# An encoder block on eight cores: down-weight slots lent one by one, token pieces taken for several units, memory products moved between passes

**Trace summary.** The page is one execution under the profiler, slowest core; times in us unless marked ns, Lnnn a source line. Parts: engine busy times, 40 slices in busy tenths (PEclk is TensorE's granted clock), DMA queues, the critical chain, the costliest instruction groups (busy, mean ns, idle before and its releaser), DMA issues.

```text
span 3453.4 us, 47305 instructions; the slowest of 8 cores (3440.3 to 3453.4 us)
## 1 busy us (share of the span) xinstructions
PE 3233.7 (94%) x16198; PEld 1607.5 (47%) x16498; DVE 2152.6 (62%) x3156; ACT 850.4 (25%) x1545; POOL 386.7 (11%) x727
## 2 busy tenths in 40 slices
PE   6999999999987999999999998998999999999996
PEld 2444444445454444444444575764444444444442
DVE  6766767664683566656574536367577576675647
ACT  3111120202541112121212534344551211112022
POOL 0010101111102011111111100000011111011111
PEclk8999999999999999999999999999999999999998
DMA  6464645656858675756657543333234545354447
GB/s 154 80 106 81 110 76 94 111 108 120 196 116 152 111 135 92 128 97 111 116 89 125 103 78 55 53 62 83 58 86 74 95 78 103 67 98 84 77 78 172
DMA packets 164952, 346.56 MB, mean 100 GB/s; under 512 B 34544, under 2 KB 56304, under 8 KB 163952
## 3 DMA queue, kind: packets, MB, share of 16 engines
q0 software_dynamic: 104496, 283.88, 47.6%
q1 hardware_dynamic: 60224, 59.65, 6.0%
HBM read 594.79 MB, written 24.12 MB: 179 GB/s over the span
## 4 chain that ended last, share of the span: by engine, by line
PE 80%; DVE 9%; DMA 5%; issue 4%; ACT 1%; DVEq 0%; SPq 0%; POOL 0%; another core or an unknown queue 0%; ACTq 0%; POOLq 0%
PE ps L1006 38%; PE ps L955 15%; PE ps L922 6%; PE ps L885 5%; PE ps L1132 4%; PE ps L893 3%; DMA wdq<-w1q 2%; PE ps L877 1%; PE ps L1189 1%; PE ps L1208 1%; PE ps L846 1%; PE ps L813 1%; DMA wfm<-wcv 1%; DVE HB L1620 1%; PE ps L1151 1%
## 5 line engine op out<-in xcount | busy, mean ns | idle before, releaser
L1843 DVE TENSOR_TENSOR sgf<-ps,sgf 128x512 f32<-128x512 f32 x360 | 245.5, 688 | 478.9 <-ACT sgf L1357 396.9
L1357 ACT COPY sgf<-ps 128x512 f32<-128x512 f32 x360 | 210.0, 586 | 1277.5 <-PE ps L1006 1264.3
L1650 DVE SCALAR_TENSOR_TENSOR HB<-ps,HB 128x1024 f32<-128x1024 f32 x336 | 406.4, 1219 | 103.6 <-PE ps L955 101.6
L1006 PE MATMUL ps<-XA,wfm 128*128 128x512 bf16 x1878 | 421.6, 379 | 6.7 <-DVE HB L1620 4.5
L1006 PEld LDWEIGHTS ps<-XA,wfm 128*128 128x128 bf16 x1920 | 187.6, 98 | 228.0 <-issue 6.3
L955 PE MATMUL ps<-actq,wdq 128*128 128x512 bf16 x1130 | 272.1, 383 | 1.1
L922 PE MATMUL ps<-actq,wdq 128*128 128x512 bf16 x1127 | 253.7, 384 | 19.6 <-DMA wdq<-w1q 10.4
L885 PE MATMUL ps<-XB,wfm 128*128 128x512 bf16 x750 | 187.5, 402 | 55.1 <-DVE XB L1557 28.3
L1394 ACT ACTIVATE sgf<-sgf 128x512 f32<-128x512 f32 x180 | 113.7, 632 | 428.6 <-DVE sgf L1843 428.6
L1006 PE MATMUL ps<-tx,wfm 128*128 128x512 bf16 x933 | 215.2, 379 | 1.4
L922 PEld LDWEIGHTS ps<-actq,wdq 128*128 128x128 bf16 x1152 | 113.3, 99 | 158.9 <-issue 28.3
(11 more groups left out here) (232 smaller groups left out, 4762.6 us busy)
## 6 DMA issues: line engine op xcount, KB each, us to landing
wfm<-w1gu POOLq DMA_DIRECT2D x176, 512.0 KB, 7.8
wdq<-w1q POOLq DMA_DIRECT2D x176, 256.0 KB, 7.0
wfm<-w2gu POOLq DMA_DIRECT2D x88, 512.0 KB, 6.4
wdq<-w2q POOLq DMA_DIRECT2D x104, 256.0 KB, 6.0
wfm<-winqk POOLq DMA_DIRECT2D x32, 512.0 KB, 5.7
HB<-xT_oth SPq DMA_DIRECT2D x32, 256.0 KB, 11.0
HB<-xT_own SPq DMA_DIRECT2D x32, 256.0 KB, 10.2
wfm<-winv POOLq DMA_DIRECT2D x16, 512.0 KB, 5.4
```

Of the source, the lines that this page charges most:

```text
L1006: ins = nc.tensor.matmul(ps[:], wt[:, at, :], rhs, start=i in (1, 2, 5) and k == 0, stop=k == 7, skip_group_check=True)
L1357: nc.scalar.copy(out=slot(i, part, q)[:], in_=PS[bank_of['a', p, part, q]][:]).then_inc(act_done.h, act_done.up(('snap', p, i, part, q)))
L1650: V.scalar_tensor_tensor(out=HB[:, oc:oc + 2, hs(col)], in0=PSA[:, b:b + 2, :], scalar=0.5, in1=HB[:, oc:oc + 2, hs(col)], op0=ALU.mult, o ...
L1843: V.tensor_tensor(out=at[:], in0=PS[bank_of[b, p, part, q]][:], in1=at[:], op=ALU.add).then_inc(dve_done.h, dve_done.up(('add', p, which, ...
```

**Old kernel.**

| what | value |
|---|---|
| time, median of 3 runs | 3460.98 us (lowest 3458.08) |
| the profiled execution | 3454.42 us; span 3453.4 us |
| spans of the eight cores | 3440.3 to 3453.4 us |
| TensorE (PE) busy | 3233.7 us, 94% |
| VectorE (DVE) / ScalarE (ACT) busy | 2152.6 us, 62% / 850.4 us, 25% |
| chain that ended last | PE 80%, DVE 9%, DMA 5%, issue 4% |
| down tile `wdq<-w1q`, 256 KB | median 7.0 us from issue to landing |
| weight tile `wfm<-w1gu`, 512 KB | median 7.8 us from issue to landing |

**Computes.**

```python
def swiglu(x, w_gate, w_up, w_down):
    return (jax.nn.silu(x @ w_gate) * (x @ w_up)) @ w_down
...
    h = h + 0.5 * swiglu(rmsnorm(h, ffn1_norm[layer]),
                         ffn1_w_gate[layer], ffn1_w_up[layer], ffn1_w_down[layer])
    h = h + hybrid_mixer(rmsnorm(h, mix_norm[layer]), positions,
                         w_in[layer], pool_w[layer], pool_scale[layer], w_out[layer])
    h = h + memory_cross_attention(rmsnorm(h, cross_norm[layer]), rmsnorm(mem, mem_norm[layer]),
                                   w_cq[layer], w_ck[layer], w_cv[layer], w_co[layer])
    h = h + 0.5 * swiglu(rmsnorm(h, ffn2_norm[layer]),
                         ffn2_w_gate[layer], ffn2_w_up[layer], ffn2_w_down[layer])
return rmsnorm(h, final_norm)
```

**Change tried.** Down tiles beyond the third of a group now take the four shared slots in the order in which the scratch buffers come free, each waiting for its own last user, and the fourth tile is issued before the last weight tile of the group's last pair. Sixteen memory products (all of `ck`) are made in pass 0 and sixteen, not twenty, in pass 1's opening. That opening's first two down tiles are issued three weight tiles earlier. In pass 0's opening each token piece is used for two units at once in the first half and for three in the second (`outer`), with the norm between. The gain for pass 1's tokens moves from VectorE to ScalarE. In the attention the merges are spread one to a step.

```diff
 def open_steps(p):
     if p == 0:
+        first = [[(part, f) for part in ('gate', 'up')] for f in range(2)]
+        posts = [[('post', part, f, hf) for f in range(2) for part in ('gate', 'up')] for hf in range(2)]
         yield from [('in', 0, k) for k in range(KC)]
-        yield plain[0]
+        yield ('outer', 0, tuple(first[0]), 0, KC)
         yield from norm_steps(0)
-        yield from scales(0, range(4))
-        for i in range(4):
-            yield plain[1 + i]
-            yield from [('in', 1, 4 * i + k) for k in range(2)]
-            yield post[i]
-            yield from [('in', 1, 4 * i + 2 + k) for k in range(2)]
+        yield ('outer', 0, tuple(first[1]), 0, KC)
+        yield from weave([('in', 1, k) for k in range(KC)], posts[0])
+        yield ('outer', 1, tuple(first[0] + first[1][:1]), 0, KC)
+        yield ('outer', 1, tuple(first[1][1:]), 0, KC)
         yield from norm_steps(1)
-        held = scales(0, range(4, KC)) + scales(1, range(KC))
-        yield from weave([st for i in range(5, 16) for st in (plain[i], post[i - 1])] + [post[15]], held)
+        yield from plain[:2]
+        held = scales(0, range(KC)) + scales(1, range(KC))
+        later = posts[1] + [('post', part, f, hf) for f in (2, 3) for hf in range(2) for part in ('gate', 'up')]
+        yield from later[:4]
+        yield from plain[2:]
+        yield from weave(later[4:], held[:24])
+        yield from held[24:]
 ...
+            def outer(hf, units, lo, hi):
+
+                for k in range(lo, hi):
+                    for part, f in units:
+                        b = (4 * hf + 2 * f + (part == 'up')) % 7
+                        m = base + ring_at[p][2 * f + (part == 'up')]
+                        if k == 0:
+                            pe.wait_ge(w_in[m % NWFM], 16 * (m // NWFM + 1))
+                            open_bank((part, p, f, hf), b)
+                        pe.wait_ge(gained_by[name], gained_by[name].at(('xn', name, hf, k)))
+                        ins = nc.tensor.matmul(PS[b], WFM[m % NWFM][:, k, :], XN[name][:, k, hs(hf)],
+                                               start=k == 0, stop=k == KC - 1, skip_group_check=True)
 ...
 def folded(p, n):
-        first = 3 * (n - NF // 2 + 4)
-        return MEMORY_KV[first:first + 3] if first >= 0 else ()
+        first = 4 * (n - NF // 2 + 4)
+        return MEMORY_KV[first:first + 4] if first >= 0 else ()
 ...
-        if g == 0 and j and t < 2:
-            steps += [('merge', j - 1, 2 * t), ('merge', j - 1, 2 * t + 1)]
+        if g == 0 and j and t < 4:
+            steps.append(('merge', j - 1, t))
 ...
-EARLY_KV = 12
+EARLY_KV = 16
 ...
-    gained_by = {'f1o': dve_done, 'mixo': act_done, 'f1w': dve_done, 'mixw': act_done, 'crs': act_done, 'f2': act_done}
+    gained_by = {'f1o': dve_done, 'mixo': act_done, 'f1w': act_done, 'mixw': act_done, 'crs': act_done, 'f2': act_done}
 ...
+            own_slots = NWDQ - len(SHARED)
+            order = list(range(own_slots)) + [own_slots + n for n, _ in shared_order.get((p, gi), [(n, None) for n in range(4)])]
+            for i, key in enumerate(keys):
+                sl = order[i % NWDQ]
+                down_at[key] = (sl, uses[sl])
+                uses[sl] += 1
+                if gi and own_slots <= i < NWDQ:
+                    lender[key] = shared_order[p, gi][i - own_slots][1]
 ...
-            if gi and 3 <= i < NWDQ:
-                q = sum(PAIRS[:gi + 1]) - 1
-                pool.wait_ge(dve_done, dve_done.at(('mul', p, 12, q)))
-                pool.wait_ge(dve_done, dve_done.at(('mul', p, 21, q)))
+            if key in lender:
+                pool.wait_ge(dve_done, dve_done.at(lender[key]))
 ...
                 for n in range(4):
+                    if n == 3 and early:
+                        load_quick(p, Wd, early[1], early)
                     if q < NF // 2:
                         load(Wgu[4 * q + n], KC)
 ...
+            order = ring_order(p)
+            for key in order:
+                if p == 1 and key == order[-2 * NF + 8 - 3]:
+                    stage_end(stage)
+                    for key_ in down_tiles[p, 0][:2]:
+                        load_quick(p, Wd, 0, key_)
```

More of the change, by code:

```diff
@@ L163, in open_units @@
         return [(part, f, hf) for f in range(4) for part in ('gate', 'up') for hf in range(2)]
+    if p == 0:
+        return [(part, f, hf) for f in (2, 3) for part in ('gate', 'up') for hf in range(2)]
     return [(part, f, hf) for f0 in (0, 2) for hf in range(2) for f in (f0, f0 + 1) for part in ('gate', 'up')]
@@ L215, in ring_order @@
             order.append(2 * st[2] + (st[1] == 'up'))
+        elif st[0] == 'outer' and st[1] == 0:
+            order += [2 * f + (part == 'up') for part, f in st[2]]
         elif st[0] == 'kv':
@@ L708, in program @@
     raw_start = table.setdefault('raw_start', {})
[L709 to L712, removed]
-            if seven(gi):
-                keys = [(p, gi, s, block) for s in range(DOWN_SETS) for block in QUARTERS]
-            elif gi == 0:
-                keys = [(p, gi, oc) for oc in range(0, KC, 2)]
-            elif p < 2:
-                keys = [(p, gi, oc) for oc in range(KC)]
-            else:
-                keys = [(p, gi, oc, hf) for hf in range(2) for oc in range(KC)]
[L721 to L727, removed]
-        if gi == 0:
-            return [(p, gi, oc)]
-        if p < 2:
-            return [(p, gi, oc), (p, gi, oc + 1)]
-        return [(p, gi, oc, hf), (p, gi, oc + 1, hf)]
-    BLOCK = {'11': 0, '21': 1, '22': 2, '12': 3, 't3': 3, 't1': 4, 't2': 5, 't4': 6}
-    DOWN_RHS = {1: '11', 2: '21', 3: '22', 4: 't4', 5: 't1', 6: 't2', 7: 't3'}
-    DOWN_BANK = {1: 'a', 6: 'a', 7: 'a', 4: 'a', 5: 'c', 3: 'c', 2: 'b'}
-    DOWN_AFTER = {6: 1, 7: 6, 4: 7, 3: 5}
-    DOWN_OUT = {1: '11', 2: '11', 6: '12', 3: '12', 4: '21', 5: '22', 7: '22'}
-    def down_sum_buffer(k, s):
-        return CMB[((1, 'gate'), (1, 'up'), (3, 'gate'))[k - 1] if s % 2 == 0 else
-                   ((2, 'gate'), (2, 'up'), (3, 'up'))[k - 1]]
-    def down_bank(which, s):
-        return {'a': 2 * (s % 2), 'c': 4, 'b': 6}[which]
-    slot_of, tenant_of = {}, {}
+    slot_of, tenant_of, shared_order = {}, {}, {}
     lent_until = {1: 11, 2: 12, 3: 22}
@@ L770, in program, with unit_keys, down_sum_buffer, down_bank @@
                     lent.setdefault(until, []).append(n)
+            shared_order[p, gi] = [(n, by) for by, n in free if n < len(SHARED)]
+    down_at, down_tiles, lender = {}, {}, {}
+    uses = [0] * NWDQ
+    for p in range(3):
+        for gi in range(len(PAIRS)):
+            if seven(gi):
+                keys = [(p, gi, s, block) for s in range(DOWN_SETS) for block in QUARTERS]
+            elif gi == 0:
+                keys = [(p, gi, oc) for oc in range(0, KC, 2)]
+            elif p < 2:
+                keys = [(p, gi, oc) for oc in range(KC)]
+            else:
+                keys = [(p, gi, oc, hf) for hf in range(2) for oc in range(KC)]
+            down_tiles[p, gi] = keys
+            own_slots = NWDQ - len(SHARED)
[6 more added lines that the diff above has]
+                    lender[key] = shared_order[p, gi][i - own_slots][1]
+    def unit_keys(p, gi, oc, hf):
+        if gi == 0:
+            return [(p, gi, oc)]
+        if p < 2:
+            return [(p, gi, oc), (p, gi, oc + 1)]
+        return [(p, gi, oc, hf), (p, gi, oc + 1, hf)]
+    BLOCK = {'11': 0, '21': 1, '22': 2, '12': 3, 't3': 3, 't1': 4, 't2': 5, 't4': 6}
+    DOWN_RHS = {1: '11', 2: '21', 3: '22', 4: 't4', 5: 't1', 6: 't2', 7: 't3'}
+    DOWN_BANK = {1: 'a', 6: 'a', 7: 'a', 4: 'a', 5: 'c', 3: 'c', 2: 'b'}
+    DOWN_AFTER = {6: 1, 7: 6, 4: 7, 3: 5}
+    DOWN_OUT = {1: '11', 2: '11', 6: '12', 3: '12', 4: '21', 5: '22', 7: '22'}
+    def down_sum_buffer(k, s):
+        return CMB[((1, 'gate'), (1, 'up'), (3, 'gate'))[k - 1] if s % 2 == 0 else
+                   ((2, 'gate'), (2, 'up'), (3, 'up'))[k - 1]]
+    def down_bank(which, s):
+        return {'a': 2 * (s % 2), 'c': 4, 'b': 6}[which]
     def raw_tile(part, second_of):
@@ L781, in tensor_program @@
         tenant = {}
-        rings = {'A': [0, 1, 2], 'S': [3, 4], 'V': [5, 6, 7], 'F': list(range(8)), 'X': list(range(6)), 'P': []}
+        rings = {'A': [0, 1, 2], 'S': [3, 4], 'V': [5, 6, 7], 'F': list(range(8)), 'X': list(range(6)), 'P': [], 'Y': [1, 2, 3, 4, 5, 6, 7, 0], 'Z': [7]}
         turn = dict.fromkeys(rings, 0)
@@ L1010, in product @@
                     pe_done.also(('wfm', m))
-            ring = 'X' if p == 1 else 'F'
+            ring = 'YXF'[p]
+            def outer(hf, units, lo, hi):
[9 more added lines that the diff above has]
+                                               start=k == 0, stop=k == KC - 1, skip_group_check=True)
+                        if k == KC - 1:
+                            ins.then_inc(pe_done.h, pe_done.up((part, p, f, hf)))
+                            if hf == 1:
+                                pe_done.also(('wfm', m))
```

(34 more changed lines are left out.)

**Estimate beforehand.** TensorE was taken to bound nearly all of the kernel, so only its waits could be won: 30 + 14 + 6 + 2 = 52 us, from 3461 to about 3409 us, with 3385 to 3436 us as the range.

**Effect.** New time over old: 0.9824, so faster.

The changed kernel took 3399.39 us against 3460.4 us before (medians of four executions each): 61 us less. The ratio is 0.9824, with a 95% interval of 0.9805 to 0.9844. The forecast was 3409 us, within 3385 to 3436 us.

A forecast was written before the change was run, and what follows sets the result against it.

The forecast's parts named there:

- 30 us of the 33.9 back: At the twelve seven-product down stages, TensorE's 33.9 us wait for the first weight sum was to shrink by 30 us.
- the change issues that tile when the first lent buffer is free: Seven-product down stages: the fourth down tile goes out one whole set of products earlier, more than the 2.8 us wait.
- the way to end slower: Opening and 15 groups: competing loads, low clock and a blocked weight queue lose 10 us plus 1 to 2 per group.
- 14 us in the opening of pass 1: Pass 1's opening: down tiles three loads earlier and four 512 KB loads fewer give 14 us back.
- 6 us in the opening of pass 0: Pass 0's opening: taking each token piece for two or three units fills waits on token pieces, 6 us back.
- VectorE and the DMA share would limit it: Pass 0's opening: VectorE, busy 57 of 73 us, and a DMA share of 0.92 hold the gain to 6 us.
- the feared contest of weight loads and token pieces: First 31 us: weight loads compete with token pieces and interleaved units run at the low clock, 10 us lost.
- 2 us for the gains on ScalarE and the spread merges: Moving the gains to ScalarE and spreading the attention's merges were together to give 2 us.

**Why the prediction was right, and where its steps missed.**

The time fell from 3460.4 to 3399.4 us, 61 us, where 52 us were forecast. The direction, the main cause and the range held; the terms of the sum did not hold as well as the sum did, and that it came so near is partly luck.

**The main cause, shown.** Each group of pairs ends in a down stage whose first set of weight sums needs the fourth down tile. Before, that tile stood in GpSimd's in-order queue behind a 512 KB weight load that waits for TensorE's last products, and behind the last activation product; TensorE waited 33.9 us for the sum over twelve stages on core 0. The change issues the tile ahead of both, and 2.7 us are left. With this lending of slots put back to its old form in the changed kernel, and nothing else, the kernel took 3460 us, while with pass 0's old opening or the old place of the memory products put back instead it took 3410 to 3414 us on the same chip: the lending is worth about 49 us more than either. With the lending alone added to the kernel before, that kernel took 0.9835 of its time, and the median core of either die 48 us less; the other parts without the lending gave the median core 8 to 13 us.

**Step "30 us of the 33.9 back": mechanism right, too small.** The twelve down stages lost 47.6 us on core 0, from 643.8 to 596.2 us: 32.3 us of idle time, and 15.3 us of slow matmuls. Core 0 is at the high end: the eight cores lost 31 to 49 us, 1.2 to 1.5 us for each microsecond of the wait that went, and their median 42 us. The sum had counted a wait as its own length. But the eight matmuls behind a wait of 2.90 us took 3.23 us in place of 1.89 us, at a granted clock of 0.55, so that on core 0 a wait of about 2.8 us cost about 4. Two of pass 2's stages had a granted clock of 1.00 throughout; they lasted 50.1 and 50.3 us before, against 49.0 us after, and are the two that gained least.

**Step "the change issues that tile when the first lent buffer is free": half of the mechanism.** The text named the buffer's wait and did not count what the tile gains by its place in the queue. With the buffers' new waits kept and the tile issued behind the last weight load, the kernel took 3428.5 us against 3396.8 and 3402.5 us of the changed kernel beside it. The stages took 634.7 us against 598.8 us on core 0, and 623.3 against 598.1 us in the median of the cores: the place makes half of the gain or more. The Trainium skill, "DMA: Bandwidth & Descriptors", section "Anatomy of one DMA — SWDGE (gpsimd) path", says that the DMA engines do not wait on semaphores: any such wait is made by the issuing sequencer before the dispatch. The trace agrees: with the tile in its old place it goes out 0.52 us after the weight load before it, which itself was held for 10.27 us. That the tile, once ahead, would block that load was named as the way to end slower; it did not come, as the load still leaves about 1 us before the stage.

**Step "14 us in the opening of pass 1": wrong in size, and in one of its two halves.** I took the 9.5 us that TensorE waited for a down tile as the price of the first two tiles, which the change issues earlier. But TensorE waits after 31 recorded matmuls of the down stage, when those two are used up (16 matmuls use one tile): it is the third tile, whose load waits for the opening's end in both kernels. It still waits 7.0 us. The waits on value weights fell from 11.2 to 5.4 us. The whole stretch with the moved products, from pass 0's fourth seven-product stage to pass 1's first, fell by 8.8 us on core 0, of which 3.3 us are that fourth stage (54.2 to 50.9 us), so at most 5.5 us belong here. The median of the cores fell by 4.3 us in all. With the memory products put back the stretch took 570.1 us in the median, against 567.3 us of a kernel with them moved on the same chip. A wait of 8.0 to 8.9 us for ScalarE at the start of pass 1, on every core, took back part of the gain; before, 4.9 to 6.1 us were waited there for ScalarE and VectorE. The gain on ScalarE alone does not account for it: with that kept and pass 0's old opening put back, 2.3 to 5.3 us were waited there, against 4.2 to 8.5 us in the kernels beside it with the new opening. How the opening of pass 0 bears on it is open.

**Step "6 us in the opening of pass 0": nothing that can be told from zero.** That VectorE and the DMA share would limit it was right, and stronger than thought. On core 0 the waits on token pieces (22.3 us in the first 125 us) fell to 5.2 us, but those for weight tiles rose from 11.5 to 25.1 us. Two units need two tiles at once while the token pieces use the DMA engines at a share of 0.93, and the kernel itself holds the second tile's load until a token piece has landed, to 12.15 us. So the feared contest of weight loads and token pieces did come, but not the low clock with it: the granted clock was 1.00 in the first 31 us and 0.97 behind them. At the end of the opening 7.0 us are waited for VectorE's activations on every core. TensorE reached its first down product 6.4 us earlier on core 0 (99.9 against 106.3 us), and the next stage 2.2 us earlier. In the median of the cores that stage began 2.3 us later than before (237.1 against 234.8 us). With the old opening put back it began at 236.5 us in the median, and with the new one at 236.8 us on the same chip.

**Step "2 us for the gains on ScalarE and the spread merges": too small.** The mixer and cross stages took 719.6 us in place of 726.1 us on core 0 (cores' median 714.5 in place of 725.5 us), and the wait of the value products on VectorE's masked scores fell from 17.9 to 12.0 us on core 0, its longest from 4.8 to 1.9 us. No run changes the merges alone. But on one chip the kernel with the lending alone took 727.5 us there in the median, with 18.0 us of that wait on core 0, and the three kernels that keep the new merges and have another part put back took 717.0 to 718.3 us, with 12.0 or 12.2 us. No other part of the change lies in that stretch, so some 10 us are put down to the merges, 5.9 us of them that wait; the rest is not traced.

**Left out of the sum.** The tail from pass 2's last plain down stage fell from 97.7 to 92.2 us. With the lending put back it took 99.8 us, against 93.3 to 94.5 us of the kernels beside it, so this is the lending's too (3 us in the median of the cores).

So the error of the sum was small because its terms erred both ways: the lending was 30 us and proved about 48, the gains and merges were 2 us and proved about 10, and the two openings were 20 us together and proved 5 or less.

**What to carry to other kernels.**

A wait of TensorE that comes back at each group can be worth more than the idle time in the list of waits: look at how long the matmuls right behind it took, and add what they lost. In an in-order queue of loads, look at what the load ahead waits for: a small tile that is needed next must stand ahead of a large one whose buffer comes free last. Look at more than one core before a small gain is believed: core 0 showed 2.2 us where the median of the eight showed a loss. And before a wait for a tile is ascribed to a load, count which tile of the stage it is.

**What the runs showed of the hardware that was not expected.**

- In the kernel with the fourth tile in its old place, a wait of 2.32 us, after one of 1.51 us, was followed by eight matmuls in 3.38 us in place of 1.89 us, at a granted clock of 0.54; after a wait of 1.51 us alone, in the changed kernel, the next eight took 1.89 us. A wait of 6.80 us, in the kernel with the lending put back, was followed by eight in 3.57 us and eight in 2.19 us: the loss does not grow in step with the wait.
- In one run (the fourth tile in its old place) cores 4 and 5 had a granted clock of 0.81 from 130 to 262 us with TensorE busy all that time, while core 6 of the same die had 1.00 and cores 2 and 3 of the other die had 0.89. Core 5's first seven-product stage began at 261.5 us, core 0's at 237.1 us. What set it off is open.
